# Mixer A's sample softmax moved in among mixer B's near keys, its page values weighted on GpSimd

**Profile.** The page is one execution under the profiler, slowest core; times in us unless marked ns, Lnnn a source line. Parts: engine busy times, 40 slices in busy tenths (PEclk is TensorE's granted clock), DMA queues, the critical chain, the costliest instruction groups (busy, mean ns, idle before and its releaser), DMA issues.

```text
span 234.0 us, 3715 instructions; the slowest of 8 cores (229.8 to 234.0 us)
## 1 busy us (share of the span) xinstructions
PE 219.4 (94%) x1388; PEld 167.5 (72%) x1388; DVE 168.0 (72%) x298; ACT 129.6 (55%) x195; POOL 49.0 (21%) x68
## 2 busy tenths in 40 slices
PE   7599999969999999989999999998899999999993
PEld 5479949925898699769969978975566365555673
DVE  1498995997933933653665978757997459999895
ACT  3698359606623724571345249528489159697361
POOL 2034267014660004823910000000000003000000
PEclk9999999997999999999999999999997999999999
DMA  4989979938996792799999999995856899992001
GB/s 81 286 236 258 293 237 267 274 74 206 292 337 188 211 266 92 221 310 215 169 198 209 303 324 343 350 346 149 273 167 176 257 306 269 281 339 45 3 0 46
DMA packets 17846, 52.06 MB, mean 222 GB/s; under 512 B 4905, under 2 KB 5165, under 8 KB 17684
## 3 DMA queue, kind: packets, MB, share of 16 engines
q1 hardware_dynamic: 14836, 43.12, 62.4%
q0 software_dynamic: 2704, 8.67, 14.9%
q10 hardware_dynamic: 288, 0.04, 0.1%
HBM read 50.82 MB, written 3.35 MB: 231 GB/s over the span
## 4 chain that ended last, share of the span: by engine, by line
PE 61%; DVE 19%; ACT 4%; issue 4%; DVEq 0%; ACTq 0%
PE pj L669 47%; DVE w_lo L1231 9%; PE tr L1030 2%; ACT w_hi L1049 2%; PE tr L922 2%; PE sc L880 2%; PE tr L857 1%; PE tr L869 1%; DVE probT L1386 1%; PE tr L903 1%; ACT merged L1105 1%; PE sc L893 1%; DVE prob L1379 1%; PE pj L693 1%; DVE merged L1611 1%
## 5 line engine op out<-in xcount | busy, mean ns | idle before, releaser
L1231 DVE TENSOR_TENSOR w_lo<-w_raw,w_hi 128x1024 fp32r<-128x1024 f32 x75 | 92.7, 1262 | 24.2 <-ACT w_hi L1049 23.7
L1049 ACT ACTIVATE w_hi<-w_raw 128x1024 fp32r<-128x1024 f32 x75 | 76.7, 1051 | 29.7 <-PE pj L669 20.3
L669 PE MATMUL pj<-h_hi,w_hi 128*128 128x258 f32 (+2 forms) x224 | 64.9, 290 | 1.2 <-DVE w_lo L1261 1.2
L669 PE MATMUL pj<-h_hi,w_lo 128*128 128x258 f32 (+2 forms) x224 | 63.1, 282 | 0.0
L669 PE MATMUL pj<-h_lo,w_hi 128*128 128x258 f32 (+2 forms) x224 | 62.9, 281 | 0.0
L669 PEld LDWEIGHTS pj<-h_hi,w_hi 128*128 128x128 f32 x224 | 42.4, 189 | 2.6 <-DVE w_lo L1261 1.5
L669 PEld LDWEIGHTS pj<-h_lo,w_hi 128*128 128x128 f32 x224 | 42.6, 190 | 0.5 <-issue 0.5
L669 PEld LDWEIGHTS pj<-h_hi,w_lo 128*128 128x128 f32 x224 | 42.5, 190 | 0.0
L669 PE MATMUL pj<-w_hi,h_hi 128*66 128x512 f32 x72 | 29.4, 409 | 0.4 <-DVE w_lo L1231 0.4
L669 PE MATMUL pj<-w_lo,h_hi 128*66 128x512 f32 x72 | 29.0, 403 | 0.0
L669 PE MATMUL pj<-w_hi,h_lo 128*66 128x512 f32 x72 | 28.9, 401 | 0.0
(11 more groups left out here) (306 smaller groups left out, 322.0 us busy)
## 6 DMA issues: line engine op xcount, KB each, us to landing
w_raw<-in_w SPq DMA_DIRECT2D x75, 512.0 KB, 7.4
xT<-in_xT SPq DMA_DIRECT2D x8, 257.0 KB, 7.9
out_buf<-in_buf POOLq DMA_DIRECT2D x6, 256.0 KB, 7.3
curve<-curve_dram POOLq DMA_DIRECT2D x6, 128.0 KB, 7.0
out_buf<-in_buf POOLq DMA_DIRECT2D x3, 254.0 KB, 7.2
toep<-gen_dram POOLq DMA_DIRECT2D x4, 176.0 KB, 13.6
w_raw<-in_w SPq DMA_DIRECT2D x2, 256.0 KB, 6.5
kv_buf<-in_buf POOLq DMA_DIRECT2D x2, 256.0 KB, 6.0
```

What stands on the lines that cost most here:

```text
L669: ins = mm(out, lhs[a], rhs[b], start=first and i == 0, stop=last and i == 2)
L1049: af(hi_of(n)[:, :], raw(n)[:, :], ACT.Copy).then_inc(S["hi"], 1)
L1231: V.tensor_tensor(lo_of(n)[:, :], raw(n)[:, :], hi_of(n)[:, :].bitcast(F32), ALU.subtract).then_inc(S["lo_v"], 1)
```

**Starting point.**

- time, median of 3 runs: 236.42 us (235.6 to 249.14)
- profiled execution, slowest core (core 3): span 234.0 us
- spans of the 8 cores: 229.8 to 234.0 us
- TensorE matmul busy: 219.4 us (94%)
- VectorE busy: 168.0 us (72%)
- ScalarE busy: 129.6 us (55%)
- GpSimd busy: 49.0 us (21%)
- mean granted TensorE clock, core 3 / core 5: 0.984 / 0.993
- chain that ended last: TensorE 61%, VectorE 19%, ScalarE 4%, issue 4%

**Task.**

```python
def fox_sample(q, k_new, v_new, logf_new, kv_pool, logf_pool, page_table):   # mixer A, 8 heads x 64
    past = kv_pool[page_table].reshape(DB, P, 2, H, dh)                      # P = 4 pages x 128 keys
    k = jnp.concatenate([past[:, :, 0], k_new], axis=1)
    v = jnp.concatenate([past[:, :, 1], v_new], axis=1)
    logf = jnp.concatenate([logf_pool[page_table].reshape(DB, P, H), logf_new], axis=1)
    cT = jnp.cumsum(logf, axis=1).transpose(0, 2, 1)
    s = jnp.einsum("nqhd,nkhd->nhqk", q, k) * ATTN_SCALE + cT[:, :, P:, None] - cT[:, :, None, :]
    return jnp.einsum("nhqk,nkhd->nqhd", jax.nn.softmax(s, axis=-1), v)
# mixer B's sample: the same over 3 groups of window keys (128, 128, 32 and the own key), 4 heads each
# layer: [qA kA vA fA zA | qB kB vB zB | gA gB] = h @ w_in; o = mixers; br0/br1 = o @ w_br; out; ple; fin
```

**Patch.**

`srow` becomes `rowA` and `rowB`, `sprob` becomes `probA` and `probB`. The A parts move to earlier places: `rowA` behind `VB1`, the exp of `row_a` to `KN0` and its normalisation to `KN1`, `probA` behind `tKO`. The own key's logit goes along with `later`. GpSimd multiplies the four pages' values with the probabilities in place and adds the pages up (7 operations of 128x512); TensorE's f32 products of the A values and their mask on VectorE go. In `ssum` four products with ones now take the summed page. The four weight tiles that VectorE splits ahead of `br0` stand two and two around the mask of B's values.

```diff
-         "KB1", "oA3", "later", "VB1", "KO", "KN0", "KN1", "tKO", "vtB", "VN0", "VN1", "sB0", "vtN", "G1", "pB0", "sB1", "srow", "G2", "oB0",
-         "pB1", "sprob", "oB1", "sval", "ssum", "G3", "br0", "br1", ...
+         "KB1", "oA3", "later", "VB1", "rowA", "KO", "KN0", "KN1", "tKO", "probA", "vtB", "VN0", "VN1", "sB0", "vtN", "G1", "pB0", "sB1", "rowB", "G2", "oB0",
+         "pB1", "probB", "oB1", "sval", "ssum", "G3", "br0", "br1", ...
@@ SyncE
                 if n == TILE0["out1"] + 3:
-                    sp.wait_ge(S["use"], TURN["svalA"] + 1)
+                    sp.wait_ge(S["use"], TURN["ssum"] + 1)
@@ GpSimd
+            def page_values():
+                moved(pool, "probA")
+                for p in range(PAGES):
+                    v = kv_past[:, p, AW:2 * AW].rearrange("k (h d) -> k h d", d=HD)
+                    G.tensor_tensor(v, v, prob_s[:, p * AH:(p + 1) * AH].unsqueeze(2).to_broadcast([P, AH, HD]), ALU.mult).then_inc(S["vprod"], 1)
+                v = [kv_past[:, p, AW:2 * AW] for p in range(PAGES)]
+                pool.wait_ge(S["vprod"], PAGES)
+                G.tensor_tensor(v[0], v[0], v[1], ALU.add)
+                G.tensor_tensor(v[2], v[2], v[3], ALU.add).then_inc(S["vprod"], 1)
+                pool.wait_ge(S["vprod"], PAGES + 1)
+                G.tensor_tensor(v[0], v[0], v[2], ALU.add).then_inc(S["vprod"], 1)
@@ TensorE
             def own_heads():
-                moved(pe, "svalA")
-                moved(pe, "svalB")
+                pe.wait_ge(S["vprod"], PAGES + 2)
+                moved(pe, "sval")
                 b = open_turn("ssum")
                 for k in range(AP_):
-                    mm(b[:, k:k + 1], row_a[:, k * P:(k + 1) * P], ones[0:AH, 0:1], start=True, stop=True)
+                    mm(b[:, k:k + 1], kv_past[:, 0, AW + k * P:AW + (k + 1) * P], ones[:, 0:1], start=True, stop=True)
...
+                elif s == "probA":
+                    pe.wait_ge(S["pns"], 1)
+                    b = open_turn("probA")
+                    for k in range(PAGES):
+                        nc.tensor.transpose(b[:, k * AH:(k + 1) * AH], row_a[:, k * P:(k + 1) * P], ident[0:AH, 0:AH])
+                    for k in range(AP_):
+                        ins = mm(b[:, 48 + k:49 + k], sel(k, AH), row_a[:, PAST:PAST + 1], start=True, stop=True)
+                    ins.then_inc(S["use"], 1)
...
                 elif s == "sval":
-                    moved(pe, "sprob")
-                    b = open_turn("svalA")
-                    for p in range(PAGES):
-                        ins = mm(b[0:AH, 0:AW], prob_s[:, p * AH:(p + 1) * AH], kv_past[:, p, AW:2 * AW], start=p == 0, stop=p == PAGES - 1)
-                    ins.then_inc(S["use"], 1)
-                    b = open_turn("svalB")
+                    moved(pe, "probB")
+                    b = open_turn("sval")
@@ ScalarE
+                    if s == "KN0":
+                        row_a_exp()
                     if s == "G2" and i == 0:
-                        rows_exp()
+                        row_b_exp()
@@ VectorE
+                    if s == "KN1":
+                        row_normalized(0)
                     if s == "G2" and i == 0:
-                        rows_normalized()
+                        row_normalized(1)
...
+                elif s == "rowA":
+                    b = turned(dve, "rowA")
+                    used(V.tensor_copy(row_a[:, 0:PAST], b[0:AH, :]), "rowA")
+                    moved(dve, "later")
+                    moved(dve, "rowA")
+                    V.tensor_reduce(st_a[:, 0:1], row_a[:, :], AX.X, ALU.max, negate=True).then_inc(S["rowx"], 1)
...
                     dve.wait_ge(S["logo"], 16)
-                    for n in LONG_WAIT:
+                    for n in LONG_WAIT[:2]:
                         lo_part(n)
                 elif s == "sval":
-                    for turn, row, n, w in (("svalA", row_a, AH, AW), ("svalB", row_b, BH, BO)):
-                        b = turned(dve, turn)
-                        used(V.tensor_tensor(row[:, 0:w], b[0:n, 0:w], const[0:n, C_SEL:C_SEL + w], ALU.mult), turn)
+                    b = turned(dve, "sval")
+                    used(V.tensor_tensor(row_b[:, 0:BO], b[0:BH, 0:BO], const[0:BH, C_SEL:C_SEL + BO], ALU.mult), "sval")
+                    for n in LONG_WAIT[2:]:
+                        lo_part(n)
```

More of the change, by code:

```diff
@@ L94 @@
     TURNS_OF[_s] = {"vtB": ["vtB0", "vtB1"], "pB0": ["pB0", "pB0n"], "pB1": ["pB1", "pB1n"], "qbcA": [], "qbcB": [],
-                    "srow": ["rowA", "rowB"], "sval": ["svalA", "svalB"], "sprob": ["sprob"]}.get(
+                    }.get(
                         _s, [] if TILES_OF[_s] or _s in ("f", "rs", "e") or _s[:3] == "gen" or _s[:2] in ("sA", "sB") else [_s])
@@ L402, in build @@
                  "qd qbc cd spread1 spread2 spread3 curve qprod logo lga rowx exs pns ph pl sigm zs og ogh ogl part mh ml sqe sqy rt_e rt_y x1 en "
-                 "fin copy out stored self_in self_a lfn warm base rooted blank w0a hi0a lo0a heads").split()
+                 "fin vprod copy out stored self_in self_a lfn warm base rooted blank w0a hi0a lo0a heads").split()
         S = {n: sem(f"s_{n}") for n in names}
@@ L623, in _ @@
                     bias_rows()
+                if s == "probA":
+                    page_values()
                 if s == "br0":
@@ L993, in _ @@
                         mm(b[:, 0:w - k * AH], ones, cols[:, k * AH:w], start=False, stop=False)
-                    mm(b[:, 0:w], ones[0:AH, :], lfn[:, :], start=False, stop=True).then_inc(S["use"], 1)
-                elif s == "srow":
+                    mm(b[:, 0:w], ones[0:AH, :], lfn[:, :], start=False, stop=True)
+                    pe.wait_ge(S["self_a"], 1)
+                    for k in range(AP_):
+                        ins = mm(b[0:AH, w:w + 1], heads_of(k, AH), selfq_a[:, k:k + 1], start=k == 0, stop=k == AP_ - 1)
+                    ins.then_inc(S["use"], 1)
+                elif s == "rowA":
                     pe.wait_ge(S["lga"], 1)
@@ L1001, in _ @@
                     ins.then_inc(S["use"], 1)
+                elif s == "rowB":
+                    pe.wait_ge(S["lga"], 1)
                     pe.wait_ge(S["self_in"], 1)
@@ L1006, in _ @@
                         nc.tensor.transpose(b[0:BH, SLOT0[g]:SLOT0[g] + r], lg_b[0:r, g, :], ident[0:r, 0:r])
-                    for k in range(AP_):
-                        mm(b[0:AH, NSLOT:NSLOT + 1], heads_of(k, AH), selfq_a[:, k:k + 1], start=k == 0, stop=k == AP_ - 1)
                     for k in range(BP):
@@ L1011, in _ @@
                     ins.then_inc(S["use"], 1)
-                elif s == "sprob":
-                    pe.wait_ge(S["pns"], 2)
-                    b = open_turn("sprob")
+                elif s == "probA":
+                    pe.wait_ge(S["pns"], 1)
+                    b = open_turn("probA")
                     for k in range(PAGES):
                         nc.tensor.transpose(b[:, k * AH:(k + 1) * AH], row_a[:, k * P:(k + 1) * P], ident[0:AH, 0:AH])
+                    for k in range(AP_):
+                        ins = mm(b[:, 48 + k:49 + k], sel(k, AH), row_a[:, PAST:PAST + 1], start=True, stop=True)
+                    ins.then_inc(S["use"], 1)
+                elif s == "probB":
+                    pe.wait_ge(S["pns"], 2)
+                    b = open_turn("probB")
                     for g in range(BG):
@@ L1019, in _ @@
                         nc.tensor.transpose(b[0:r, c0:c0 + BH], row_b[:, SLOT0[g]:SLOT0[g] + r], ident[0:BH, 0:BH])
-                    for k in range(AP_):
-                        mm(b[:, 48 + k:49 + k], sel(k, AH), row_a[:, PAST:PAST + 1], start=True, stop=True)
                     for k in range(BP):
@@ L1087, in forget_parts, with row_a_exp, row_b_exp @@
                 af(fr[:, :], fa[:, :], ACT.Exp, scale=-1.0).then_inc(S["fl"], 1)
-            def rows_exp():
+            def row_a_exp():
                 act.wait_ge(S["rowx"], 1)
                 af(row_a[:, :], row_a[:, :], ACT.Exp, bias=st_a[:, 0:1], accum_out=st_a[:, 1:2]).then_inc(S["exs"], 1)
+            def row_b_exp():
                 act.wait_ge(S["rowx"], 2)
@@ L1416, in tail_base, with row_normalized @@
                 dve.wait_ge(S["base"], k + 1)
[L1418 to L1423, removed]
+            def row_normalized(k):
+                st, row = (st_a, row_a) if k == 0 else (st_b, row_b)
+                dve.wait_ge(S["exs"], k + 1)
+                link(V.reciprocal(st[:, 2:3], st[:, 1:2]))
+                V.tensor_scalar(row[:, :], row[:, :], st[:, 2:3], None, ALU.mult).then_inc(S["pns"], 1)
             def low_own(s):
@@ L1436, in gated @@
             def gated():
-                moved(dve, "sprob")
+                moved(dve, "probA")
+                moved(dve, "probB")
                 dve.wait_ge(S["self_a"], 1)
@@ L1545, in _ @@
                     b = turned(dve, "later")
```

(22 more changed lines are left out.)

**Effect.** Slower: a run takes 1.8% more time than it did.

The changed kernel took 241.66 us (median of 4 runs, 241.08 to 242.08), the kernel before on the same chip 237.19 us (median of 4 runs, 235.6 to 249.14). Some executions of any kernel here are slower because the cores of one die are granted less clock, the 249.14 us among them; ratios leave them out, and where too few others are left there is no ratio. The ratio is 1.0178, with a 95% interval from 1.0122 to 1.0233: slower by 1.8% (1.2 to 2.3%), where 234.2 us was predicted, with a range up to 237.0.

The account below looks back on a forecast made before the run. TensorE was taken to bound the kernel, its products nearly gapless from 176 us on, if VectorE's splits keep up. The terms -3.7 - 0.5 + 1.5 + 0.7 gave about -2 us: 234.2 us, likely 231.0 to 237.0.

Parts of the forecast that it names:

- TensorE waits for the normalised row: At `probA`, TensorE arrives about 148.0 us, VectorE splits until 149.2 us, then normalises `row_a`: a stall of some 1.5 us.
- The sum: Whole kernel: -3.7 - 0.5 + 1.5 + 0.7, about -2 us, giving 234.2 us.
- the f32 products: TensorE from 178.7 us on core 3: removing the A values' products saves 3.4 to 4 us, 3.7 in the total.
- unfavourable case: From `probA` to B's first products: GpSimd holds three splits at 2.9 us, 3 us slip, clock falls: about 238 us.
- GpSimd's company: From about 150 to 159 us, seven GpSimd operations slow VectorE's splits: 0.5 to 1 us on the path.
- the bad case: GpSimd holds three VectorE splits at 2.9 us; B's exp and products slip 3 us more; about 238 us with lower clock.
- VectorE's relief: VectorE before 176 us: one mask fewer and about 2 us of row work moved to an idler stretch, saving 0.5 us.

**Why the prediction was wrong.**

**The cause.** The change puts a wait of 1.6 us and eight tiny products on TensorE between two projections, among transposes that stood there before. On every core the granted clock falls from 1.00 to 0.50 (2.4 to 1.2 GHz) in the wait or within about 2 us behind it and stays there for 14 to 17 us, though TensorE then runs without a gap. That costs some 6 us, more than the change saves. With nothing but a wait of 1.9 us added to the kernel before at this place, that kernel became 3.1% slower (247.82 us against 241.9), and in one and the same execution a core whose clock fell there needed 92.9 us from the transposes ahead of it (those of `kvO_tok`) to the end, one whose clock stayed up there 88.1 us, although this one had a short fall later, worth another 1.7 us. With the changed kernel's wait removed by earlier normalisation and its tiny products left in place, a core whose clock fell needed 87.3 us, one whose clock stayed 81.3 us, with the same instructions. "TensorE: Matmul & The Clock Gate" in the Trainium skill, section "What's actually happening", says that a hardware monitor sets the array's clock by how busy the engine has been recently; the traces agree in that the fall comes at a wait of 1.6 to 1.9 us or at tiny products, and nothing in them explains why the clock then stays down for 14 to 17 us of work without a gap.

**The account.** On core 3 the distance from the transposes of `kvO_tok` to mixer B's first scores grew from 6.7 to 16.1 us, by 9.4 us: 1.6 of wait, 1.3 for the moved products at full speed (what they took on a core whose clock stayed up), and so 6.5 for the clock. From the scores to the end it shrank from 79.5 to 74.3 us, by 5.2 us: 1.7 for a short fall of the clock that this core had only before, behind 178 us, and 3.5 for the change. Ahead of the stretch it lost 1.2 us, 0.7 of them for the other products that the change moved there (mixer A's logits turned to rows, the own key's logit); the rest was not traced. Together, 9.4 - 5.2 + 1.2, this is the 5.4 us between its spans of 234.0 and 239.4 us.

**TensorE waits for the normalised row: right.** The prediction read from the trace that, when TensorE comes to the products that turn mixer A's probabilities (`probA`), VectorE would split a tile until 149.2 us while TensorE came at 148.0, and forecast some 1.5 us of wait. It was 1.58 us.

**What the wait costs: the step that failed.** The sum took the wait at its own length, 1.5 us. The prediction knew that the clock can fall, since it had priced the f32 products by it, and named a lower clock behind the wait only in its unfavourable case, without a term of its own. The term was 6 to 6.5 us, the largest of all, and it came on all eight cores. Putting it into the sum (-2 + 6.5) gives 4.5 us of loss, and the medians, 241.66 and 237.19, differ by 4.5 us. That they fit so closely is in part luck: the change saved 1 us less than the sum had, four cores also lost their short fall of the clock, and the middle one of the other three runs of the kernel before, without its 249.14 us, is 236.42 us.

**Where the fall comes from: wider than the wait.** Taking the wait away was not enough. With the row normalised early and the tiny products in place the clock fell on seven of eight cores, one of them without any gap; with the tiny products one projection later, with no wait at all, it fell on all, but for 3 to 10 us only. Wait and tiny products each suffice here on most cores. With the tiny products behind the 512-column projection `G1` this stretch kept 1.00 on all cores, and shorter falls came further on. Which part the transposes around the place have in it was not tried, and why one core of eight escapes stays open.

**GpSimd's company: feared for nothing here.** The sum had 0.7 us for VectorE's splits beside GpSimd, up to 3 us in the bad case. Splits did stretch, to 1.99 and 2.20 us from 1.22. But with GpSimd's operations cut to almost nothing core 3 took the same 16.1 us from the transposes to the scores, and the kernel was no faster (2.4% above the kernel before): VectorE had over 3 us of idle time ahead of the first stretched split. What the company costs at full clock was not measured by itself. "SBUF — State Buffer" in the Trainium skill, section "SBUF: two separate sides", calls the port pair that the two engines share an exclusive lock, held for the whole instruction; the trace of the kernel with `probA` behind `G1` agrees with it: two small operations of VectorE took 0.97 and 1.19 us there instead of 0.16 and 0.36, and each ended within 0.2 us behind an operation of GpSimd.

**What the change saves: somewhat less than counted.** The sum had 3.7 us for the f32 products and 0.5 for VectorE's relief, less 0.7 for GpSimd's company: 3.5 us. On a core whose clock stayed up, with the row normalised early and so no wait for it, the kernel was 3.2 us shorter from the transposes of `kvO_tok` to the end than on such cores of the kernel before (81.3 against 84.5 us). Against that stand the 0.7 us of products moved ahead of this distance, so 2.5 us are left. The f32 products themselves filled 3.4 us at full clock; which of the smaller terms was off was not separated.

**What to carry to other kernels.**

Where TensorE runs without gaps, price a wait or a run of tiny products not by its own length but by the clock behind it: here a wait of 1.6 to 1.9 us brought some 6 us more. When a small stage is moved, ask first whether its input is ready when TensorE arrives, and then what products stand around it; read `PEclk` of every core before and after, and compare cores of one execution whose clock differed. And measure distances between two fixed stages rather than whole spans: of the kernel before, those from the transposes of `kvO_tok` to the end repeat to 0.1 us between cores and chips with the same falls of the clock (84.5 us with none, 86.2 us with the short one), while spans differ by several us. Start such a distance ahead of everything that the change moves, or add what it leaves out.

**What the runs showed of the hardware.**

- The same wait and the same products lower the clock on one core and not on its neighbour: with the wait alone seven of eight cores fell and one did not; with the tiny products and no wait for the row likewise.
- Once fallen, the clock stayed at 0.50 for 14 to 17 us in the changed kernel with TensorE busy throughout (10.00 of 10.00 us from 160 to 170 on core 3). It rose at 168.0 us on core 3, as the 512-column products of `G1` began, and on every core 2 to 5 us behind the start of mixer B's first scores, which have 512 columns too. What raises it was not tried.
- A short fall of 3.4 us costs 1.7 us from `kvO_tok` to the end (86.2 against 84.5 us), one of 14 us 6.0 us (87.3 against 81.3 us).
- A GpSimd multiplication of 128x512 f32 by a column spread over 64 took 1.04 us, a plain addition of that size 1.27 us, and 2.13 us where it began during a split of VectorE.
